# The overflow comparison of a routed expert layer, and the place of one weight load in the queue

## The edit

The comparison is made with 64 (`BLK`) in place of 1, and a picked expert's overflow is lowered by 64 in place of 1. In layer 0, the second block of the gated mixer's input weights (`dense(8)`, 2 MB) is issued behind the combine's loads; `dense(7)` stays where it was.

```diff
                 if l == 0:
-                    for q in (7, 8):
-                        dense(q)
+                    dense(7)
...
             experts(0)
             combine(0)
+            dense(8)
...
-                link(dve.scalar_tensor_tensor(val[:, :, 0:PAIRS], novh, 1.0, by_half(c_("pick")), ALU.is_equal, ALU.add))
+                link(dve.scalar_tensor_tensor(val[:, :, 0:PAIRS], novh, float(BLK), by_half(c_("pick")), ALU.is_equal, ALU.add))
                 link(dve.tensor_reduce(most, val, AX.X, ALU.max))
                 link(dve.tensor_tensor(ret, val[:, :, 0:PAIRS], most.to_broadcast([P, 2, PAIRS]), ALU.is_ge))
-                link(dve.tensor_tensor(novh, novh, ret, ALU.subtract))
+                link(dve.scalar_tensor_tensor(novh, ret, -float(BLK), novh, ALU.mult, ALU.add))
```

## The program it belongs to

```python
g_sel = argmax(lg)                                     # one of 4 groups
top_v, top_j = top_k(le_g, 2)                          # two of its 8 experts
gates = p_grp[:, None] * softmax(top_v)
expert_id = g_sel[:, None] * 8 + top_j
...
y = (silu(xb @ w_gate[e]) * (xb @ w_up[e])) @ w_down[e]
out[tok] += y * gate                                   # both experts of the row
```

## Baseline

| | before |
|---|---|
| median of 3 runs | 1113.15 us (1112.18 to 1114.21) |
| the profiled execution's own time | 1111.22 us |
| its span | 1109.3 us |
| mean granted TensorE clock | 0.942 |
| TensorE busy | 925.7 us (83%) |
| VectorE busy | 381.1 us (34%) |
| ScalarE busy | 279.8 us (25%) |
| hardware DMA queue | 259.73 MB, 59.1% of 16 engines' span |
| chain that ended last | PE 60%, DMA 23%, DVE 7%, ACT 3% |

### One profiled run, no edit

How to read it: one execution, slowest core, us unless ns; L and a number is a source line. 1 busy time by engine, 2 the same in 40 slices (tenths; PEclk the granted TensorE clock), 3 DMA queues, 4 the chain that set the end, 5 groups by cost and what they waited for, 6 DMA issues and landing times.

```text
span 1109.3 us, 14963 instructions
## 1 busy us (share of the span) xinstructions
PE 925.7 (83%) x5736; PEld 608.7 (55%) x5736; DVE 381.1 (34%) x984; ACT 279.8 (25%) x588; POOL 154.6 (14%) x130
## 2 busy tenths in 40 slices
PE   6999998999939998878973999999759997789850
PEld 4556554455426665445632779987636663446420
DVE  3048995444371110011118456332541111001107
ACT  4122224455421111011124523321311111111112
POOL 0000620000001111111201233240011110111110
PEclk9999998999968999999995999999869999999995
DMA  8210123500179999999997022254389999999946
GB/s 280 83 38 23 60 78 152 200 20 20 74 287 356 421 419 420 421 421 369 419 361 235 29 86 85 77 227 190 143 336 420 419 421 420 421 410 418 409 178 229
DMA packets 66376, 279.48 MB, mean 252 GB/s; under 512 B 15389, under 2 KB 22429, under 8 KB 39818
## 3 DMA queue, kind: packets, MB, share of 16 engines
q1 hardware_dynamic: 55946, 259.73, 59.1%
q0 software_dynamic: 10368, 18.90, 4.6%
HBM read 270.39 MB, written 27.08 MB: 268 GB/s over the span
## 4 chain that ended last, share of the span: by engine, by line
PE 60%; DMA 23%; DVE 7%; ACT 3%; issue 3%; POOL 3%; SPq 2%; POOLq 0%; ACTq 0%; PEldq 0%; DVEq 0%
DMA ring<-in_moe_w_down 18%; PE bank L1469 12%; PE bank L1773 11%; PE bank L1788 8%; PE bank L1444 7%; PE bank L1417 6%; PE bank L1888 5%; PE bank L1517 3%; PE bank L1456 2%; DMA ring<-in_moe_w_up 2%; PE bank L1581 1%; PE bank L1651 1%; POOL mid L586 1%; SPq L395 1%; DVE mid L1003 1%
## 5 line engine op out<-in xcount | busy, mean ns | idle before, releaser
L1773 PE MATMUL bank<-ring,mid 128*64 128x256 f32 x1984 | 229.7, 388 | 31.0 <-DMA ring<-in_moe_w_gate 15.3
L1773 PEld LDWEIGHTS bank<-ring,mid 128*64 128x64 f32 x1984 | 160.3, 140 | 108.6 <-issue 37.5
L682 ACT ACTIVATE mid<-bank 128x512 f32<-128x512 f32 (+6 forms) x186 | 87.3, 510 | 267.9 <-PE bank L1788 141.8
L1417 PE MATMUL bank<-con,mid 128*128 128x128 f32 (+2 forms) x634 | 99.3, 296 | 47.4 <-DVE mid L1003 33.2
L1788 PE MATMUL bank<-ring,mid 128*64 128x512 f32 x496 | 114.9, 605 | 26.9 <-DMA ring<-in_moe_w_down 15.4
L1417 PEld LDWEIGHTS bank<-con,mid 128*128 128x128 f32 (+2 forms) x634 | 81.3, 179 | 81.2 <-issue 36.7
L1469 PE MATMUL bank<-dw,hT 128*128 128x402 f32 (+1 forms) x384 | 106.5, 461 | 0.6 <-PE bank L1469 0.6
L1313 DVE TENSOR_TENSOR mid<-mid,bank 128x256 f32<-128x256 f32 x34 | 14.3, 421 | 265.9 <-ACT mid L899 265.9
L608 POOL DMA_INDIRECT y_rows<-mid,tab x34 | 34.2, 1007 | 408.8 <-DVE mid L1321 382.1
L1788 PEld LDWEIGHTS bank<-ring,mid 128*64 128x64 f32 x496 | 37.3, 138 | 83.2 <-issue 64.8
L1469 PEld LDWEIGHTS bank<-dw,hT 128*128 128x128 f32 (+1 forms) x384 | 58.1, 178 | 41.9 <-issue 8.4
(11 more groups left out here) (238 smaller groups left out, 1156.5 us busy)
## 6 DMA issues: line engine op xcount, KB each, us to landing
ring<-in_moe_w_gate SPq DMA_DIRECT2D x58, 1024.0 KB, 18.1
ring<-in_moe_w_up SPq DMA_DIRECT2D x58, 1024.0 KB, 20.5
ring<-in_moe_w_down SPq DMA_DIRECT2D x58, 1024.0 KB, 20.3
hT<-in_moe_w_down SPq DMA_DIRECT2D x8, 1024.0 KB, 18.9
dw<-in_moe_w_gate SPq DMA_DIRECT2D x8, 1024.0 KB, 14.6
dw<-in_moe_w_up SPq DMA_DIRECT2D x8, 1024.0 KB, 17.0
dw<-in_gm_w_in SPq DMA_DIRECT2D x4, 2048.0 KB, 19.0
ring<-y_rows SPq DMA_DIRECT2D x8, 1024.0 KB, 7.9
```

Of the source, the lines that this page charges most:

```text
L682: return act.activation(dst, src, ACT.Copy, scale=scale)
L1417: return pe.transpose(dst, src, ident[0:k, 0:k])
L1773: ins = pe.matmul(ps[2 + b][64 * k:64 * k + 64, FE * i:FE * i + FE], xT[:, b, c, 64 * k:64 * k + 64], w[:, k, i, c, :], start=(c == 0), st ...
```

## A guess before measuring

The chain at the end of the second expert phase was taken to run through an overflow pass. 1113.15 us less 13.2 (pass) and 0.9 (weight block) gave 1099.0 us, range 1095.5 to 1113.0.

## Timing with the edit

Run time went down by 1.8%.

The changed kernel takes 1092.78 us (median of 4 runs, 1091.71 to 1094.57), the kernel before beside it 1112.66 us. The ratio is 0.9823, with a 95% interval of 0.9801 to 0.9846: 19.7 us less (the two medians differ by 19.9 us).

A forecast was written before the change was run, and what follows sets the result against it.

The forecast's parts named there:

- That the pass would disappear: End of layer 1's experts: up to two overflow experts, one even and one odd, ride in the added step without extra loads.
- What the pass costs: End of layer 1: without the pass, combine's loads issued at 1065.01 instead of 1078.22, 13.2 us gained.
- What the block in layer 0 costs: End of layer 0: the second mixer weight block causes at most a few us of the wait, taken as 0.9 us.
- The sum: Whole kernel: 1113.15 us less 13.2 for the pass and 0.9 for the block, 1099.0 us.
- the pass stays: Layer 1: two overflow experts of the same parity, or one numbered under 6, would keep the pass; about 1112.5 us.
- That the late block would not be missed: Layer 0: issued behind the combine's loads, the block lands long before its split, which waits for the combine.

## Afterwards

### Why the prediction was right in direction and too small

The main cause of the 19.7 us is that the overflow pass at the end of layer 1 no longer runs. Before, the overflow counts (multiples of 64) were compared with 1, no expert was ever picked, and the rows beyond 64 went through a pass of their own behind the last main step; after, they ride in the added step, which ran anyway. Six weight loads of 1 MB are gone, and the wait from the last main scatter to the loads that combine the rows fell from 19.13 to 2.76 us in that layer. The rest of the gain, 3.1 us, is one weight block of 2 MB that no longer stands in front of layer 0's last scatter. With the mended comparison alone the kernel took 1095.52 us beside 1111.69 us, 16.2 us less. With the weight block moved alone it took 1108.62 us, 3.1 us less.

- **That the pass would disappear** was forecast, with a doubt whether the overflowing experts could be picked (one of even and one of odd number at most, none numbered under 6). They could: the ring took 56 loads of each kind in place of 58. Whether it was one expert or two was not tried, and the traces don't say.
- **What the pass costs** was forecast as the difference of two waits, 19.13 us from the last main scatter to the combine's loads in layer 1, less 5.92 us, the same wait in layer 0 where no pass ran: 13.2 us. This is the step that failed, by the size of what was subtracted. Without the pass layer 1 waits 2.76 us, so the pass cost 16.4 us. The 5.92 us of layer 0 were no plain scatter: two weight blocks of 2 MB had been queued in front of it, and the prediction took over their cost as if it were the scatter's.
- **What the block in layer 0 costs** was forecast as 0.9 us, because the DMA engines moved only 20 GB/s in the last 3 us of that wait, which was read as a block that is almost in. This term failed too, and it was the same mistake once more. The wait fell from 5.92 to 3.32 us, 2.6 us, when the block was moved. And with two such blocks put in front of the scatter of layer 1, which took 2.76 us without them, the wait became 6.01 us. The block was almost in: 15 of its 16 completions had come by 581.85 us, but the last came at 585.41 and the scatter's last at 585.58. A mean DMA share of 0.05, about one engine of sixteen (0.0625), fits this: one trailing part holds the whole transfer's completion, and a mean over engines hides it. The Trainium skill, DMA: Bandwidth & Descriptors, section "Latency and other measured facts", says that two of the sixteen engines are usually slower than the rest; these traces show a part that trails but don't name its engine, so whether it was one of those stays open.
- **The sum** would have been 1113.15 - 16.4 - 2.6 = 1094.2 us with the two waits right, in place of 1099.0, and so below the stated range as the measurement was (the kernel before, measured again beside the changed one, took 0.5 us less than the 1113.15 us of the sum). The measured 1092.78 us lay 2.7 us under the range's lower end of 1095.5. Both errors had one source and went the same way, so the range, made wide on the side of "the pass stays", had nothing for it on the other side.
- **That the late block would not be missed** held: it was issued at 584.27 us and landed at 602.1, 10.8 us before its split into a high and a low part began, and the output product of that mixer started 3.29 us earlier than before. Some 0.7 us of the 3.98 us had been given back by then; the first 16 products of that mixer took 4.74 us on the chain against 4.08 before. They began 4 us earlier, at 600.31 us, and the granted clock was 0.50, its lower level, from 600 to 602 us and 0.87 from 602 to 604; before, they began at 604.28, with 0.73 from 604 to 606, so fewer of them ran at the lower level.
- **That the six loads of the pass are not what it costs** was not said in the prediction, and it is what a reader might think first: 6.3 MB at the 420 GB/s of the stream are 15 us. With these loads left out the kernel took 1110.95 us beside 1111.69 us, no measurable difference. They had been issued while the last main step was still to run, and landed just as the pass came to use them, the last at 1069.21 us with the down products at 1069.35. The pass costs a chain: gate and up 7.1 us, the hidden rows, down 3.65 us, evictions, index copies and the scatter, each behind the other with nothing to overlap.

### What to carry to other kernels

A rare-case loop behind a pipelined one can cost its full latency, with no overlap, even if its loads are hidden, as the 16.4 us for 22 rows did here; room in a step that runs anyway saves that latency. When a wait of one place is used as the price of another, check that the same things stand in the queue in front of both; here the price of one scatter was off by 3.2 us. A low mean bandwidth does not say that the transfers in flight are nearly done: look at when the last part of each one landed. Transfers that nobody needs yet belong behind the ones that the chain waits for, also when their bytes would seem to fit in before.

### What the runs showed of the hardware

A scatter from the GpSimd queue moved only the slots in use, by its packets: 51 rows of 4 KB (209 KB) at the end of layer 1 and 69 rows (283 KB) at the end of layer 0. With nothing in flight it had landed 2.67 and 3.23 us after its issue, and the next loads were issued 2.76 and 3.32 us after it. The overflow pass's scatter of 22 rows (90 KB) took 2.66 us to land, no less than that of 51 rows. Behind two weight blocks of 2 MB on the sync engine's queue the same scatters took 5.82 to 5.92 us, though in the kernel before the engines moved only 20 GB/s over the last 3 us of that. The Trainium skill, DMA: Bandwidth & Descriptors, section "Anatomy of one DMA — SWDGE (gpsimd) path", gives a fixed 2.0 us and the bytes at 436 GB/s, an estimate of 2.5 us for the 209 KB and 2.65 us for the 283 KB. The landings after 2.67 and 3.23 us lie 0.2 and 0.6 us above the estimate, and those behind the loads lie more than 3 us above it.

One profile had a granted clock of 1.00 between 30 and 60 us and another 0.94, for the same code, and by 57 us its chain of work was 1.25 us ahead (56.50 against 57.75 us at the same point). It is found by comparing the chains at a point ahead of the change.
